# Gathering 48 up rows during the selection, so that an output group takes ten or eleven rows in place of twelve

## The chip, the core and the metric

The kernel runs on one core of a Trainium2 chip. The metric is the time of one execution on the device in microseconds, the median of several. A core has TensorE (PE, matrix products), VectorE (DVE), ScalarE (ACT), GpSimd (POOL) and SyncE (SP), which only issues transfers here. Each runs its own queue in order, and they wait for one another through semaphores.

## What is computed

One layer of a decoder: a mixer (a convolution and a gated recurrence), then PEER, a retrieval among 128 x 128 experts of one neuron each. The changed part lies in PEER: for each of 1024 tokens and 8 heads the 16 best experts are found, and the token's output is the gated sum of their value rows.

```python
s1, i1 = lax.top_k(sc[:, :, 0], PEER_TOPK)
s2, i2 = lax.top_k(sc[:, :, 1], PEER_TOPK)
cand = (s1[..., :, None] + s2[..., None, :]).reshape(t, PEER_HEADS, PEER_TOPK * PEER_TOPK)
top_s, ci = lax.top_k(cand, PEER_TOPK)
experts = (jnp.take_along_axis(i1, ci // PEER_TOPK, axis=-1) * PEER_N_KEYS
           + jnp.take_along_axis(i2, ci % PEER_TOPK, axis=-1))
gate = jax.nn.softmax(top_s, axis=-1).astype(xn.dtype)
...
u = u_tab[eb]
act = jax.nn.gelu(jnp.einsum('thkd,td->thk', u, xb), approximate=False)
return jnp.einsum('thk,thkd->td', gb * act, v_tab[eb])
```

## The kernel before

The tokens are eight tiles of 128. Six of them, the dense tiles, are computed for all experts: TensorE forms every activation (up table times tokens), and later multiplies the gated activations with the whole value table. Tiles 0 and 1, the gathered tiles, take only the experts they chose: 128 up rows and 128 value rows a token, each fetched as one gather of 128 rows of 4 KB, 512 KB. For an up row VectorE forms the dot product with the token (out in `dot`), for a value row it adds the weighted row to an accumulator in PSUM.

**Selection stage** (`select_and_activate`, L1213). It has 128 slots, one for each block of the up table. In a slot TensorE makes two units of 24 matmuls (L1370 to L1372). ScalarE takes their Gelu (L1423), and splits the next block into a high half and a scaled copy (L85, L86); GpSimd makes the low half `w_low` (L91), for the block after next, in a ring of two. SP loads blocks (L80) and stores activations (L1345).

- Slots 0 to 63 are eight turns of eight slots. In each VectorE searches one tile (`search`): 16 searches over keys, 8 over candidates, two large compares (L1582, signal `chosen`), then the softmax (L1587 to L1591), and a sum (L1595) of what GpSimd has multiplied meanwhile: 16 multiplications (L1486, here "hits"), which stand in GpSimd's queue behind the low half of slot 5 and ahead of that of slot 6.
- Slots 64 to 111 spread the gates into a dense form, on all engines, and slots 112 to 127 stand alone. In these 64 slots tile 0's 128 up rows are gathered, two a slot (L1501), and multiplied by VectorE (`take`, L1649).

**Output stage** (`combine`). It has 32 groups of four value columns. For each group SP loads gates and activations (L1760, L1763, 1.5 MB each) and four value columns of 512 KB (L1751). VectorE weighs the activations (L1900), ScalarE makes the high halves of values and weights (L1807, L1810), GpSimd the low halves (L1835, L1840), and TensorE makes six result pairs (L1791 to L1793), each of which VectorE adds up (L1935). Between these GpSimd issues twelve gathers a group (L1862). In groups 0 to 15, the first phase, eight are up rows of tile 1 (products at L1909) and four value rows of tile 0. In groups 16 to 31, the second, eight are value rows of tile 1 and four of tile 0 (L1913). Between them tile 1's dots go through a Gelu (L1814), and VectorE makes its weights (L1946). ScalarE does that Gelu by hand-written order behind the splits of group 17:

```python
body(GROUPS // 2, 0, GROUPS // 4, False)
body(GROUPS // 2 + 1, 1, GROUPS // 4, False)
if between is not None:
    between()
```

GpSimd's queue within a group sets what comes when: low halves of columns 0 and 1, copies of the row numbers (L1848 to L1854), three gathers, column 2, three gathers, column 3, six gathers. The group before must have used a row's buffer. TensorE's group starts when all eight low halves are there.

## Time and profile before

| | us |
|---|---|
| median of 3 runs | 3010.97 (3010.51 to 3011.09) |
| span of the profiled execution | 3009.2 |
| TensorE / VectorE / ScalarE / GpSimd busy | 2800.9 / 2150.3 / 1108.8 / 1745.0 |
| selection turns | about 770 to 1290 |
| spread slots, then slots alone | about 1290 to 1760, 1760 to 1895 |
| output stage | 1895 to 3009.2 |

The profiled execution is one run, looked at by the hardware profiler. Its times are of that run, and its span is 1.8 us under the median. Busy shares are averages over stages that have different limits, so each stage is read by itself: the slices give what each engine does in it, the waits say whom an engine waited for, and the timeline says in what order.

### The profile page before, as it was taken

What the parts mean: (1) busy time and instruction counts of PE and PEld (TensorE: products, weight loads), DVE (VectorE), ACT (ScalarE), POOL (GpSimd) and SP (SyncE); (2) the same over time, 40 slices, a digit from 0 to 9 for tenths busy, and PEclk for the clock granted to TensorE, in tenths of its full rate; (3) what the DMA queues carried; (4) which work ended last, traced back from release to release, by engine and by line L of the source; (5) the groups of instructions that cost most, each with busy time, mean ns of one, the idle gap of its engine ahead of it and who ended that gap; (6) DMA issues with size and microseconds to landing.
All of it is one profiled execution on the core that took longest, in us unless ns stands there. A gap on an engine that the chain in (4) does not pass through costs nothing. (4 is left out here: it accounts for less than half of the span.)

```text
span 3009.2 us, 46640 instructions
## 1 busy us (share of the span) xinstructions
PE 2800.9 (93%) x15784; PEld 1528.7 (51%) x15880; DVE 2150.3 (71%) x3988; ACT 1108.8 (37%) x1502; POOL 1745.0 (58%) x1611
## 2 busy tenths in 40 slices
PE   6998999999999999989999999589999979999997
PEld 3445754455555555556666666244444434444443
DVE  3898864211677777679999964477777768777877
ACT  4353443122444444456776743212221221212212
POOL 1333421011344444467777767588888877888884
PEclk8998998999999999999999999799999999999999
DMA  3230030111233333368878887799999998999995
GB/s 118 77 133 29 1 122 27 43 42 42 95 109 112 118 112 110 110 247 307 316 307 314 304 298 252 254 352 360 352 354 347 358 333 295 353 343 361 349 365 216
DMA packets 264822, 657.14 MB, mean 218 GB/s; under 512 B 17312, under 2 KB 115872, under 8 KB 261552
## 3 DMA queue, kind: packets, MB, share of 16 engines
q1 hardware_dynamic: 190592, 386.72, 35.7%
q0 software_dynamic: 74160, 269.52, 23.9%
q8 instruction: 41, 0.67, 0.1%
q14 instruction: 29, 0.24, 0.0%
HBM read 546.59 MB, written 110.10 MB: 218 GB/s over the span
## 5 line engine op out<-in xcount | busy, mean ns | idle before, releaser
L91 POOL TENSOR_TENSOR w_low<-w_ring,w_high 128x1024 f16<-128x1024 f32 x164 | 371.5, 2266 | 879.9 <-ACT w_ring L86 878.9
L1370 PE MATMUL psum<-region_y,w_high 128*128 128x384 f16 x2048 | 670.5, 327 | 22.0 <-POOL w_low L91 20.3
L1372 PE MATMUL psum<-region_y,w_low 128*128 128x384 f16 x2048 | 670.2, 327 | 0.0
L1371 PE MATMUL psum<-region_y,w_high 128*128 128x384 f16 x2048 | 670.1, 327 | 0.0
L1791 PE MATMUL psum<-vh,wh 128*128 128x512 bf16 x1504 | 573.9, 382 | 59.8 <-DVE region_x L1935 28.4
L1792 PE MATMUL psum<-vl,wh 128*128 128x512 bf16 x1504 | 574.1, 382 | 37.5 <-POOL wl L1840 35.7
L1793 PE MATMUL psum<-vh,wl 128*128 128x512 bf16 x1504 | 573.4, 381 | 1.7
L1807 ACT ACTIVATE vh<-w_ring 128x1024 bf16<-128x1024 f32 x128 | 135.3, 1057 | 818.6 <-DMA w_ring<-in_v_t_dram 577.1
L1935 DVE TENSOR_TENSOR region_x<-region_x,psum 128x1024 f32<-128x1024 f32 x192 | 234.0, 1219 | 149.2 <-PE psum L1793 137.7
L1791 PEld LDWEIGHTS psum<-vh,wh 128*128 128x128 bf16 x1536 | 151.0, 98 | 290.6 <-issue 70.7
L1835 POOL TENSOR_TENSOR vl<-w_ring,vh 128x1024 bf16<-128x1024 f32 x128 | 273.5, 2137 | 42.5 <-ACT vh L1807 40.0
L1423 ACT ACTIVATE ge<-psum 128x384 f32<-128x384 f32 x256 | 125.4, 490 | 448.6 <-PE psum L1372 446.8
L1370 PEld LDWEIGHTS psum<-region_y,w_high 128*128 128x128 f16 x2048 | 200.8, 98 | 152.1 <-issue 26.2
L1372 PEld LDWEIGHTS psum<-region_y,w_low 128*128 128x128 f16 x2048 | 200.9, 98 | 134.1 <-issue 2.4
L1371 PEld LDWEIGHTS psum<-region_y,w_high 128*128 128x128 f16 x2048 | 201.0, 98 | 126.7 <-issue 2.2
L1793 PEld LDWEIGHTS psum<-vh,wl 128*128 128x128 bf16 x1536 | 151.2, 98 | 183.9 <-issue 4.7
L1792 PEld LDWEIGHTS psum<-vl,wh 128*128 128x128 bf16 x1536 | 151.0, 98 | 179.0 <-issue 3.9
L1840 POOL TENSOR_TENSOR wl<-at,wh 128x768 bf16<-128x768 f32 x128 | 212.5, 1661 | 1.8 <-ACT wh L1810 1.8
L1464 ACT ACTIVATE scores<-psum 128x512 f32<-128x512 f32 x192 | 188.9, 1088 | 36.5 <-PE psum L1403 36.4
L85 ACT ACTIVATE w_high<-w_ring 128x1024 f16<-128x1024 f32 x164 | 172.9, 1054 | 71.3 <-DMA w_ring<-in_u_t_dram 50.7
L86 ACT ACTIVATE w_ring<-w_ring 128x1024 f32<-128x1024 f32 x164 | 171.7, 1047 | 0.0
L1900 DVE TENSOR_TENSOR at<-at,gt 128x768 f32<-128x768 f32 x128 | 119.6, 996 | 72.5 <-issue 37.8
(253 smaller groups left out, 4942.6 us busy)
## 6 DMA issues: line engine op xcount, KB each, us to landing
w_ring<-in_u_t_dram SPq DMA_DIRECT2D x128, 512.0 KB
w_ring<-in_v_t_dram SPq DMA_DIRECT2D x128, 512.0 KB
acts_dram<-ge SPq DMA_DIRECT2D x128, 384.0 KB
gates_dram<-scores SPq DMA_DIRECT2D x24, 2048.0 KB
gt<-gates_dram SPq DMA_DIRECT2D x32, 1536.0 KB
at<-acts_dram SPq DMA_DIRECT2D x32, 1536.0 KB
w_ring<-in_w_stream_dram SPq DMA_DIRECT2D x20, 512.0 KB, 3.5
w_ring<-in_w_q_dram SPq DMA_DIRECT2D x16, 512.0 KB, 3.4
```

The costliest lines, as they stand in the source:

```text
L85: act.activation(self.wh[:, s, :], self.wf[:, s, :], ACT.Copy, scale=WS)
L91: pool.tensor_tensor(self.wl[:, s, :], self.wf[:, s, :], self.wh[:, s, :], ALU.subtract).then_inc(self.w_lo, 1)
L1370: pe.matmul(a, uh[:, par, row], xh[:, n, cols], start=(n == 0), stop=False)
L1371: pe.matmul(a, uh[:, par, row], xl[:, n, cols], start=False, stop=False)
L1372: last = pe.matmul(a, ul[:, par, row], xh[:, n, cols], start=False, stop=(n == KC - 1))
L1464: act.activation(tile[:, u, :, at:at + 4].rearrange("p c t -> p t c"), psum[:, 4 + 2 * r + b, :].rearrange("p (t c) -> p t c", t=4), ACT.C ...
L1791: pe.matmul(a, wh[:, par, c, rows], vh[:, par, c, cols], start=(c == 0), stop=False)
L1792: pe.matmul(a, wh[:, par, c, rows], vl[:, par, c, cols], start=False, stop=False)
L1793: last = pe.matmul(a, wl[:, par, c, rows], vh[:, par, c, cols], start=False, stop=(c == CPG - 1))
L1835: pool.tensor_tensor(vl[:, par, c, :], vf[:, c % 2, :], vh[:, par, c, :], ALU.subtract).then_inc(v_lo, 1)
L1840: pool.tensor_tensor(wl[:, par, c, :], at[:, par, c, :], wh[:, par, c, :], ALU.subtract).then_inc(w_lo, 1)
L1935: dve.tensor_tensor(a, a, banks, ALU.add).then_inc(y_ok, 1)
```

## The change

In turns 1 and 2 of the selection GpSimd issues two pairs of up rows of tile 0 (in slots 1 and 2), in turns 3 to 7 four pairs (slots 1 to 4): 24 pairs, 48 rows. VectorE takes them in the same turn, between `chosen` and the softmax. The rows lie in the score tiles of turns that are over. Through the 64 slots behind, two rows a slot go on as before, so that they end tile 0 and do 48 rows of tile 1 as well. For a slot VectorE waits once for both rows in place of once for each.

In the first phase of the output stage a group then has five up rows and five value rows of tile 0, with the up rows first, and in the second eleven value rows, eight of tile 1 and three of tile 0. ScalarE's Gelu of tile 1 moves ahead of the last value column of group 16.

The buffers of the output stage's gates, activations and high value halves move into the score tile, which now outlives the selection. In the slots that stand alone SP loads gates and activations of groups 0 and 1, as four pieces each (slots 1 to 8), and in the last two slots value columns 0 and 1. VectorE's weighing of group 0 moves to the start of the stage.

```diff
+    FEW, MANY = 2, 4
+    FEW_TURNS, ALL_TURNS = 3, TB
+    AHEAD = FEW * (FEW_TURNS - 1) + MANY * (ALL_TURNS - FEW_TURNS)
...
+            def alone(s, par, j):
+
+                if j >= ALONE - 2:
+                    sp.wait_ge(u_lo, s + 1)
+                    head.load_values(sp, par, par)
+                pick(s, par, None, j)
+                if j == 1:
+                    for u in range(2):
+                        sp.wait_ge(g_st[u], 16 * (SPREAD // LOOP))
+                if 0 < j <= 2 * PIECES:
+                    head.load_piece(sp, (j - 1) // PIECES, (j - 1) % PIECES)
...
+                if n is not None and not (isinstance(n, int) and n == 0) and 1 <= j <= groups:
+                    k = j - 1
+                    if groups == FEW:
+                        taken = FEW * n - FEW
+                        after(pool, pre, 2)
+                        after(pool, sc_in, FEW)
+                    else:
+                        taken = MANY * n - (MANY * FEW_TURNS - FEW * (FEW_TURNS - 1))
+                        after(pool, sc_in, MANY)
+                    gather(taken + k, k, 2 + k, 0, SLOT_ROWS * taken)
                 if more(s):
                     ring.low(pool, par, s + 2)
...
+            def take(group, slot, seen, tile):
+
+
+                after(dve, dot_ok, group)
+                dve.wait_ge(row_in[slot], seen)
+                for j in range(SLOT_ROWS):
+                    a = row[slot * SLOT_ROWS + j]
+                    dve.scalar_tensor_tensor(out=a, in0=a, scalar=1.0, in1=xtok[tile], op0=ALU.mult, op1=ALU.mult,
+                                             accum_out=dots[:, j:j + 1]).then_inc(row_used, 1)
+                dve.wait_ge(row_used, SLOT_ROWS * group + SLOT_ROWS)
+                dve.tensor_copy(dot[:, tile, ds(SLOT_ROWS * group - SEL * tile, SLOT_ROWS)],
+                                dots[:, :]).then_inc(dot_ok, 1)
...
                 last.then_inc(chosen, 1)
 
+                if groups:
+                    take_ahead(n, groups)
                 dve.wait_ge(e_ok, n + 1)
...
+    U_ONE, V_FIRST = 5, 5
+    V_ONE, V_LAST = SEL // PHASE, SEL // PHASE - V_FIRST
...
+    SHARE_U, SHARE_V = (2, 2, 2, 2, 1, 1), (2, 2, 2, 2, 2, 1)
+    CHUNKS_U, CHUNKS_V = ((0, 3), (3, 6), (6, 8), (8, 10)), ((0, 3), (3, 6), (6, 9), (9, 11))
...
+                    if at_switch(g) and (what, c) == ("v", CPG - 1):
+                        act.wait_ge(dot_ok, PHASE)
+                        act.activation(dot[:, 1, :], dot[:, 1, :], ACT.Gelu, scale=1.0 / XS).then_inc(gelu_ok, 1)
```

GpSimd's queue in a selection turn from slot 4 on, before. `w_low` is the low half, the other row the 16 hits:

```order
143 L91 TENSOR_TENSOR w_low<-w_ring,w_high 128x1024
144 L89 REGISTER_ALU
145 L91 TENSOR_TENSOR w_low<-w_ring,w_high 128x1024
146 L1481 REGISTER_ALU
147 L1486 TENSOR_TENSOR tk_work<-tk_work,tk_bidf 128x256 x16
148 L89 REGISTER_ALU
149 L91 TENSOR_TENSOR w_low<-w_ring,w_high 128x1024
```

The same place after, in a turn of four pairs:

```order
198 L1253 ISA
199 L1579 TENSOR_TENSOR u_spare<-u_zero 128x1
200 L1580 ISA
201 L1580 COPY u_step_rows<-rows 128x2
202 L1582 REGISTER_ALU
203 L1584 TENSOR_TENSOR u_spare<-u_zero 128x1
204 L1586 DMA scores<-in_u_rows_dram,u_step_rows 128x1024 x2
205 L90 REGISTER_ALU
206 L92 TENSOR_TENSOR w_low<-w_ring,w_high 128x1024
```

A pair of gathers now stands ahead of the low half of each of slots 1 to 4; low half and hits of slot 5 keep their places.

VectorE's queue behind the two large compares, before:

```order
437 L1582 TENSOR_TENSOR tk_work<-tk_cabf,cf 128x2048 x2
438 L1587 TENSOR_REDUCE tk_es<-tk_ex 128x8
439 L1533 MEMSET tk_spare 128x1
440 L1588 RECIPROCAL tk_es<-tk_es 128x8
441 L1533 MEMSET tk_spare 128x1
442 L1591 TENSOR_TENSOR tk_sel<-tk_ex,tk_es 128x128
```

and after, in a turn of two pairs (a turn of four has the two rows for a pair four times):

```order
437 L1702 TENSOR_TENSOR tk_work<-tk_cabf,cf 128x2048 x2
438 L1624 SCALAR_TENSOR_TENSOR scores,u_dots<-scores,u_first_tok 128x1024 x2
439 L1627 COPY dot<-u_dots 128x2
440 L1624 SCALAR_TENSOR_TENSOR scores,u_dots<-scores,u_first_tok 128x1024 x2
441 L1627 COPY dot<-u_dots 128x2
442 L1709 TENSOR_REDUCE tk_es<-tk_ex 128x8
```

The products stand between the compares, whose end lets GpSimd begin the hits, and the softmax.

ScalarE's queue at the switch of the output stage (`wh` is the split of a weight block, `vh` or `scores` that of a value column, `dot` the Gelu), before:

```order
649 L1807 ACTIVATE vh<-w_ring 128x1024
650 L1810 ACTIVATE wh<-at 128x768
651 L1807 ACTIVATE vh<-w_ring 128x1024
652 L1810 ACTIVATE wh<-at 128x768
653 L1814 ACTIVATE dot<-dot 128x128
```

and after:

```order
647 L1935 ACTIVATE scores<-w_ring 128x1024
648 L1938 ACTIVATE wh<-scores 128x768
649 L1932 ACTIVATE dot<-dot 128x128
650 L1935 ACTIVATE scores<-w_ring 128x1024
651 L1938 ACTIVATE wh<-scores 128x768
652 L1935 ACTIVATE scores<-w_ring 128x1024
```

The Gelu has moved up by five splits of pairs, from behind group 17 to ahead of group 16's last column.

## Rows read from the trace of the kernel before

**Rows 1.** The slices asked for by stage; the second line names their columns.
```profile
core 0: us, PE busy (x) PEld busy (x) DVE busy (x) ACT busy (x) POOL busy (x), PEclk, DMA share, GB/s
1895.00:1928.00 33.00, 0.75 (x2) 0.43 (x4) 13.99 (x10) 11.09 (x13) 18.26 (x11) 0.50 0.91 302
1967.60:2458.50 490.90, 470.65 (x2115) 210.84 (x2160) 376.77 (x461) 106.87 (x120) 422.70 (x421) 0.99 0.96 353
2458.50:2504.50 46.00, 30.33 (x130) 13.35 (x134) 25.69 (x26) 7.37 (x9) 27.57 (x29) 0.85 0.83 289
2504.50:2963.90 459.40, 439.70 (x1986) 197.43 (x2026) 360.26 (x311) 99.72 (x112) 398.18 (x393) 1.00 0.94 345
2850.60:2882.80 32.20, 31.09 (x143) 14.00 (x144) 25.61 (x24) 7.17 (x8) 28.63 (x29) 1.00 0.97 357
1755.00:1895.00 140.00, 133.94 (x834) 80.52 (x832) 63.14 (x86) 50.64 (x71) 89.49 (x92) 0.98 0.70 243
```

**Rows 2.** The waits between 770 and 1260: engine, for whom, us, times, longest.
```profile
PE psum L1370 <- POOL w_low L91: 16.5, 7, 2.4
```

**Rows 3.** Timeline of one selection turn: start, us, engine, line, operation, idle before.
```profile
913.36 2.13 POOL L91 TENSOR_TENSOR w_low<-w_ring,w_high 128x1024 f16<-128x1024 f32 x1 [5.67 <-ACT w_ring L86]
...
938.00 4.22 DVE L1582 TENSOR_TENSOR tk_work<-tk_cabf,cf 128x2048 f32<-128x2048 f32 x1
...
944.89 2.13 POOL L91 TENSOR_TENSOR w_low<-w_ring,w_high 128x1024 f16<-128x1024 f32 x1 [4.82 <-ACT w_ring L86]
...
946.97 11.04 POOL L1486 TENSOR_TENSOR tk_work<-tk_work,tk_bidf 128x256 f32<-128x256 f32 x16
...
947.03 0.81 DVE L1591 TENSOR_TENSOR tk_sel<-tk_ex,tk_es 128x128 f32<-128x128 f32 x1
...
957.97 2.13 POOL L91 TENSOR_TENSOR w_low<-w_ring,w_high 128x1024 f16<-128x1024 f32 x1
```

**Rows 4.** Timeline of the output stage, GpSimd, ScalarE and VectorE.
```profile
2538.17 1.65 POOL L1840 TENSOR_TENSOR wl<-at,wh 128x768 bf16<-128x768 f32 x1
...
2853.22 0.94 POOL L1862 DMA_INDIRECT region_y<-in_v_t_dram,step_rows  x1 [0.30 <-issue]
...
2874.28 1.06 ACT L1807 ACTIVATE vh<-w_ring 128x1024 bf16<-128x1024 f32 x1 [19.44 <-DMA w_ring<-in_v_t_dram]
...
2875.41 2.14 POOL L1835 TENSOR_TENSOR vl<-w_ring,vh 128x1024 bf16<-128x1024 f32 x1
...
2962.22 1.64 POOL L1840 TENSOR_TENSOR wl<-at,wh 128x768 bf16<-128x768 f32 x1
...
2990.23 1.22 DVE L1935 TENSOR_TENSOR region_x<-region_x,psum 128x1024 f32<-128x1024 f32 x1
...
2995.41 1.22 DVE L1935 TENSOR_TENSOR region_x<-region_x,psum 128x1024 f32<-128x1024 f32 x1
```

**Rows 5.** Timeline where a product and a low half meet, VectorE and GpSimd.
```profile
1311.58 1.22 DVE L1649 SCALAR_TENSOR_TENSOR tk_work<-tk_work,tk_sc 128x1024 f32<-128x1024 f32 x1
...
1311.86 2.93 POOL L91 TENSOR_TENSOR w_low<-w_ring,w_high 128x1024 f16<-128x1024 f32 x1 [9.67 <-ACT w_ring L86]
```

**Rows 6.** The waits from 1800 to the end.
```profile
POOL vl L1835 <- ACT vh L1807: 40.0, 15, 8.1
...
PE psum L1792 <- POOL wl L1840: 35.7, 1, 35.7
```

**Rows 7.** Timeline at the head of the output stage, VectorE and GpSimd.
```profile
1914.97 6.35 DVE L1900 TENSOR_TENSOR at<-at,gt 128x768 f32<-128x768 f32 x4
...
1926.69 0.90 POOL L1848 TENSOR_TENSOR spare<-zero 128x1 f32<-128x1 f32 x1
```

**Rows 8.** Timeline at the switch of phases, VectorE and GpSimd.
```profile
2466.52 3.56 DVE L1900 TENSOR_TENSOR at<-at,gt 128x768 f32<-128x768 f32 x4 [4.60 <-issue]
...
2481.67 0.29 DVE L1946 TENSOR_TENSOR weight<-dot,row_gate 128x128 f32<-128x128 f32 x1 [11.59 <-ACT dot L1814]
...
2489.40 0.20 POOL L1860 TENSOR_TENSOR spare<-zero 128x1 f32<-128x1 f32 x1 [11.11 <-DVE psum L1913]
```

More of the change, by code:

```diff
@@ L316, in hybrid_block @@
         dot = sb(top, "dot", [P, GATHERED, SEL], F32)
+        scores = sb(top, "scores", [P, TB, HP, NK], F32)
+        head = Head(sems, scores, gates, acts, v_t, buffers[0])
+        with ExitStack() as inner:
+            queries(nc, inner, sb, sems, psum, xh, xl, ring_q, w_q, ring_u, u_t, keys, scores)
         with ExitStack() as ctx:
[L318 to L320 removed]
@@ L1299, in select_and_activate, with slots @@
     EXP_IN = 19
-    def slots(eng, pick, spread, between=None):
+    def slots(eng, pick, spread, between=None, unroll=None, few=None, last=None):
         for j in range(PICK):
             pick(j, j % 2, 0, j)
-        with eng.Fori(1, TB) as n:
-            for j in range(PICK):
-                pick(PICK * n + j, j % 2, n, j)
+        for start, end, body in (((1, TB, pick),) if few is None else (
+                (1, FEW_TURNS, few), (FEW_TURNS, ALL_TURNS, pick))):
+            with eng.Fori(start, end) as n:
+                for j in range(PICK):
+                    body(PICK * n + j, j % 2, n, j)
         if between is not None:
@@ L1513, in load_iota, with take_ahead, take_next, search @@
                 pool.wait_ge(step, STEPS * TB)
-                pool.dma_start(xtok, normed[0, :, :]).then_inc(iota_in, 16)
-                gather(0, 0)
-                gather(1, 1)
+                pool.dma_start(xtok[1], normed[1, :, :]).then_inc(iota_in, 16)
+                gather_next(0, 0, 0)
+                gather_next(1, 1, 0)
             pool.memset(zero[:, :], 0.0).then_inc(zero_ok, 1)
             pool.wait_ge(zero_ok, 1)
-            slots(pool, pick, spread, load_iota)
+            slots(pool, pick, spread, load_iota, few=few, last=last)
         @blk.vector
         def _(dve):
-            def search(n):
+            def take(group, slot, seen, tile):
[8 more added lines that the diff above has]
+                                dots[:, :]).then_inc(dot_ok, 1)
+            def take_ahead(n, groups):
+                if groups == FEW:
+                    taken = FEW * n - FEW
+                else:
+                    taken = MANY * n - (MANY * FEW_TURNS - FEW * (FEW_TURNS - 1))
+                for k in range(groups):
+                    first = 1 if k < FEW else FEW_TURNS
+                    take(taken + k, 2 + k, 32 * n - 32 * (first - 1), 0)
+            def take_next(q, slot, turn, tile):
+                seen = 32 * turn + (32 if slot < 2 else 32 * ALL_TURNS)
+                take(q + AHEAD, slot, seen, tile)
+            def search(n, groups):
                 done = [0]
@@ L1711, in combine, with used, seen, column @@
     sq_ok, rms_ok, rs_ok, o_ok, stored = (sems(f"f_{n}") for n in ("sq", "rms", "rs", "out", "stored"))
-    ORDER = [j for i in range(TWO) for j in (2 * i, 2 * i + 1, ONE + i)]
-    assert len(ORDER) == BOTH == O and ONE == 2 * TWO
+    def used(g, of_u):
+        return N_U * g if of_u else N_V * g + (N_U - N_V) * PHASE
+    def seen(g, j):
+        return 16 * g + 16 if j < N_U else 16 * g + 16 - 16 * PHASE
+    def column(of_u, j):
+        kind, k = (PLAN_U if of_u else PLAN_V)[j]
+        return k + (U_ONE if of_u else V_ONE) if kind == "first" else k
+    def at_switch(g):
+        return isinstance(g, int) and g == PHASE
     def is_first(g):
@@ L1718, in split_order @@
     def split_order(g):
-        order = [(what, c) for c in range(CPG) for what in ("v", "w")]
-        return sorted(order, key=lambda o: o[0]) if is_first(g) else order
+        return [(what, c) for c in range(CPG) for what in ("v", "w")]
     v_rows = v_t.rearrange("c p n -> (c p) n")
@@ L1728, in total, with groups @@
         return acc[t] if t < GATHERED else h_acc[:, t, :]
-    def groups(eng, body, between=None):
+    def groups(eng, body):
         body(0, 0, 0, True)
@@ L1935, in add @@
                     dve.tensor_tensor(a, a, banks, ALU.add).then_inc(y_ok, 1)
-                    take(g, 2 * q, of_u)
-                    take(g, 2 * q + 1, of_u)
+                    share = SHARE_U if of_u else SHARE_V
+                    for j in range(sum(share[:q]), sum(share[:q + 1])):
+                        take(g, j, of_u)
                     if isinstance(g, int) and g == GROUPS - 1 and q >= 2:
                         finish(q - 2)
-                if of_u:
-                    dve.wait_ge(row_used, BOTH * g + BOTH)
-                    dve.tensor_copy(dot[:, 1, ds(ONE * g, ONE)], dots[:, :]).then_inc(dot_ok, 1)
             def weights(i):
@@ L1947, in weights @@
                 dve.wait_ge(weight_ok, i + 1)
+            weigh(0, 0, 0)
             weights(0)
```

296 lines of the change are left out of this document (174 added, 122 removed).

## The prediction

> **What bounds the kernel now.** I read the profile from the whole to the place. The slices by stage come first [rows 1]: in each, what TensorE does against the length of the stretch, since only time in which it stands can be won, and only a longer stretch on its path can cost any. The gap between selection and output (1895 to 1928) has 0.75 of 33 us busy, at a granted clock of 0.50 (1.2 GHz); the output groups 470.65 of 490.9 and, with the step after the switch, 439.70 of 459.4; the switch between the two phases of the output stage 30.33 of 46.0. Then I asked of each stretch, the selection too, which wait ends last.
>
> *Selection.* TensorE's own waits there are 16.5 us in 7 times for GpSimd's w_low, 2.4 us a turn [rows 2]. The timeline of one turn shows why [rows 3]. GpSimd, in one queue, does the low half of slot 5 at 944.89, then the 16 hit multiplications (946.97, 11.04 us), and only then, at 957.97, the low half for which TensorE's next turn waits. So the hits stand on TensorE's path, and whatever lengthens them lengthens the turn. VectorE ends its two large compares at 942.22 (938.00 and 4.22) and has about 1 us of work until the hits are done at 958.0. The change puts its new work into that hole.
>
> *Output groups.* In the group shown, 32.2 us of the second phase [rows 1], GpSimd has no wait but those of issue: 12 gathers at 1.24 us (0.94 and 0.30), eight low halves of 2.14 and 1.65, and small ones [rows 4]. TensorE has 31.09 us of work in it [rows 1]; six result pairs 5.18 us apart, as at the end of the last group where nothing else limits (2990.23 to 2995.41), are 30.9 to 31.1 us, and I take 30.9 [rows 4]. The DMA engines are at 0.97 with 357 GB/s. So GpSimd and the DMA are both full at 32.2, and TensorE has about 1.3 us of slack. Between the last low halves of two groups, the first phase has 15 steps in 490.9 us, 32.7 each [rows 1]; the second has 13 from 2539.8 to 2963.9, 32.6 each [rows 4].
>
> **The change part by part.** The sum starts from the profiled execution, 3009.2 us; the runs' median is 1.8 us above it.
>
> *1. 24 pairs of up rows taken during the selection: +41 us.* Turns 1 and 2 get two pairs each, turns 3 to 7 four. Each pair costs GpSimd about 3.3 us of index copies and two gathers. These stand ahead of the low half of slots 1 to 4, where GpSimd waits 5.67 us for ScalarE [rows 3]. That wait is the cover of the gathers, and I cost them at nothing; without it their 3.3 us would stand ahead of the low half in each of 24 slots, up to 79 us in all. On VectorE a pair is two products of 1.22 us and a copy [rows 5], four pairs about 12 us with their waits, in a hole of 15.8 us. Each holds the engine for some 1.15 us of its 1.22. By the hole alone that is free. But the hole is where GpSimd multiplies. Where a product of two SBUF operands on VectorE meets a GpSimd tensor operation, one waits for the other whole: GpSimd's low half that started at 1311.86, under a product that ended at 1312.8, took 2.93 us where 2.13 is usual [rows 3, 5]. The small product at 947.03 took 0.81, one hit's length, so the two engines take turns and VectorE does not wait for all 16. Per turn of four pairs: 942.2 to 944.9 holds two products, the other six meet the low half and the hits and each holds GpSimd for 1.15 us, 6.9, plus 0.4 for the copies, 7.3 us. Per turn of two pairs: two products meet it, 2.5 us. The last hit is that much later, and TensorE already waits behind it. 5 x 7.3 + 2 x 2.5 = 41.5, taken as 41. Bounds: 0, if the products slip between the hits without holding them; 55, if all eight products hold it and VectorE's chain (44 us of search, 20 of hits and products, 5 of the sum) becomes the turn. I take the middle mechanism since the rows show the full wait.
>
> The trace shows these waits in whole instructions [rows 3, 5]. The Trainium skill (SBUF — State Buffer, "Who interferes with whom") says the same of a VectorE operation with two SBUF inputs against GpSimd: the shared port pair is an exclusive lock, held for the whole instruction. It speaks against placing these products beside the hits, and by it the sum has the 41; by idle time alone it would be 0.
>
> *2. The first gate, activation and value blocks loaded in the last 16 slots: +2.* Eight pieces of 0.79 MB and two value columns go on SP's queue behind the stores. The stretch now moves 243 GB/s at share 0.70 [rows 1]; with 0.79 MB a slot of 7.8 us it is near 340. The up-table loads of the next slots stand behind them on SP. TensorE stands for 6.1 of the 140 us now [rows 1]; I take a third more, +2, since the transfers still fit, and as bounds 0 and 12, that is three times as much standing (1.5 us for each of eight slots).
>
> *3. Head of the output stage: -12.* Before, the stage begins at about 1895 and waits for loads that are issued only then; VectorE starts to weigh at 1914.97, and GpSimd ends the last low half at 1926.7, for which TensorE waited 35.7 us [rows 6, 7]. Now the first columns, gates and activations lie there, and GpSimd starts at about 1896.4: eight low halves at 2.13 and 1.64 are 15.1, plus 4 to 7 for the eight weighings and the copy that meet them (a set of four took 6.35 there and 3.56 elsewhere [rows 7, 8]), so 1916 to 1918, some 10 us earlier. Ten gathers in place of twelve give 2.5 more, and group 1, whose low halves hang on GpSimd's queue alone, starts at about 1955.6 in place of 1967.6 [rows 1]. Bounds -6 and -20.
>
> *4. Groups: -38.5.* GpSimd's 32.2 loses two gathers in the first phase (29.7) and one in the second (31.0); TensorE's 30.9 then ends last in the first, and the two tie in the second. The bytes fall from 11.5 MB to 10.5 and 11.0, at 357 GB/s 29.4 and 30.8 us, so the DMA is no longer first in one phase and ties in the other. With some jitter I take 31.1 and 31.5: 15 x 1.6 + 13 x 1.1 = 24 + 14.5. Bounds -48 (30.9 and 31.0) and 0.
>
> *5. The switch: -17.* TensorE stalls because VectorE's weights wait 11.59 us for a Gelu that ScalarE does behind all of group 17's splits, and GpSimd then waits 11.11 for VectorE [rows 8]. With the up rows first in a group, the dots are complete in the middle of group 15 and the Gelu stands before the last column of group 16. The step 2458.5 to 2504.5 becomes 33 (31.4 and 1.6 for the weights and the copy), -13; the next, 35.3, becomes 31.5, -4. Bounds -10 and -19.
>
> *6. Tail.* One product less behind the last result, -1.3 [rows 4].
>
> Sum: 41 + 2 - 12 - 38.5 - 17 - 1.3 = -25.8; 3009.2 - 25.8 = 2983.4, and with the 1.8 above the execution 2985.
>
> **The rivals.**
> *A. The hole is free after all: 2944.* Nothing of the 41 is paid. For it speaks the 15.8 us of idle time; against it every row in which two-operand work of both engines meets.
> *B. Loads set the pace, slower: 3027.* The first value column of a group stands on SP behind 3.1 MB of gates and activations; in the group shown ScalarE split it at 2874.28, just over 1 us before GpSimd made its low half at 2875.41 [rows 4]; in 15 cases, two of them at the head, GpSimd waited for such a split, 40.0 us in all [rows 6]. If its landing moves with the group and not with the gathers, part 4 gives nothing and the step after the switch stays: 2985 + 38.5 + 4 = 3027. Without part 4 the rest is +12.7, so over 28 steps the change is slower if a group gains under 0.45 us. Against it: the column shares the DMA with gathers, and these are what is taken away.
> *C. The pieces delay the up loads: 2997.* 1.5 us in each of eight slots, or as much lost again at the head because the gathers of group 0 delay the columns of group 1.
>
> The slices put the output groups at 345 to 357 GB/s [rows 1]. The Trainium skill (SBUF — State Buffer, "A bandwidth-pool intuition that's wrong (but worth ruling out)") gives HBM to one core about 358 GB/s; by that figure, as an estimate, the second phase cannot be under 30.8 us a group, and what would remain of rival B is its latency.
>
> **How the numbers follow.** Forecast 0.57, with a range of its own of 2970 to 3000; A 0.18; C 0.12; B 0.13. Two runs of this kernel can be told apart at about 0.2%, 6 us. Faster than 3005: the forecast, A and nearly all of C less a little at their edges, 0.81. Within 6 us: the upper edges, 0.07. Slower: most of B, 0.12. The range takes in A and C and leaves out B: 2942 to 3008.
>
> **What would show it.** Part 1: the selection turns grow by about 7.3 us in turns 3 to 7, the hits of a turn from 11.0 to about 18, the product at VectorE reads 1.8 to 3.2 us there, and TensorE's wait for w_low in the selection from 16.5 to near 58; turns that don't grow mean A. Part 2: TensorE idle in the 16 slots grows by no more than a few us. Part 3: the idle time of TensorE at the head falls from 35.7 to about 24. Parts 4 and 5: steps of 31.1 and 31.5, GpSimd with small waits in the first phase, no 11 us waits at the switch. Steps that stay at 32.6 with ScalarE waiting for the value column mean B. The prediction is wrong in its sign if the steps stay while the turns grow.

## The result, and the profile after

The changed kernel takes 3004.85 us (median of 12 runs, 2994.94 to 3020.46), the kernel before, in 12 runs beside them, 3013.39 (3010.51 to 3020.2). The ratio is 0.9966, with a 95% interval of 0.995 to 0.9982: faster by 0.3%, where 0.9% was forecast. The time lies inside the wide range of 2942 to 3008, which took in rivals A and C, and outside the forecast's own 2970 to 3000. The profiled execution of the changed kernel has a span of 3009.8 us, 0.6 more than that of before. Its run took 3011.68 us, 6.8 above the median of its 12. The sums below are made between these two profiles, since only they can be split by stage, so the 8.5 us between the medians do not show in them.

| stretch | before | after | change | forecast |
|---|---|---|---|---|
| last hit of turn 0 to last hit of turn 7 | 460.1 | 491.1 | +31.0, with turn 0 +31.8 | +41 |
| last hit to last low half of group 0 | 640.8 | 630.8 | -10.0 | -10 and pieces +2 |
| from there to group 1's | 40.8 | 36.8 | -4.0 | -2 |
| 15 steps of the first phase | 490.9 | 490.2 | -0.7 | -24 |
| the step of the switch | 46.0 | 31.1 | -14.9 | -13 |
| the 14 steps behind it | 459.4 | 459.3 | -0.1 | -14.5 and -4 |
| the end | 45.3 | 43.9 | -1.4 | -1.3 |

The slices by stage, after: the slots alone, the step of the switch, the first phase and the second, for the lines of [rows 1]:

```profile
core 0: us, PE busy (x) PEld busy (x) DVE busy (x) ACT busy (x) POOL busy (x), PEclk, DMA share, GB/s
...
1790.00:1925.00 135.00, 131.51 (x807) 78.37 (x805) 51.58 (x83) 49.50 (x70) 79.00 (x91) 0.99 0.86 297
...
2475.50:2506.60 31.10, 31.10 (x145) 14.07 (x144) 25.86 (x23) 7.16 (x8) 28.18 (x28) 1.00 0.96 350
1985.30:2475.50 490.20, 468.43 (x2157) 209.59 (x2158) 341.17 (x388) 107.62 (x121) 386.82 (x392) 1.00 0.89 321
2506.60:2965.90 459.30, 440.20 (x2020) 196.72 (x2018) 340.67 (x295) 100.24 (x112) 380.01 (x379) 1.00 0.91 333
```

GpSimd's busy time in the first phase fell from 422.70 to 386.82 us, and the DMA engines from a share of 0.96 at 353 GB/s to 0.89 at 321. Both limits that the prediction had named gave way, and the 15 steps stayed at 32.7 us on the mean (30.6 to 35.9). TensorE's busy time, 468.43 us, is as before. So something else took over.

The waits name it. The first fence has GpSimd's in the output groups (1984 to 2966), the second ScalarE's and VectorE's from 1800 to the end:

```profile
POOL vl L1959 <- ACT scores L1935: 93.5, 25, 7.0
POOL region_y L1998 <- issue: 67.8, 238, 1.2
```

```profile
ACT scores L1935 <- DMA w_ring<-in_v_t_dram: 777.1, 123, 23.3
...
DVE scores L2035 <- DMA scores<-acts_dram: 109.7, 30, 6.8
```

GpSimd's wait for the high half of a value column was 40.0 us in 15 times before [rows 6], of these 27.1 in 13 in the groups. It is now 93.5 in 25, and VectorE waits 109.7 us for activations. The timeline of one group shows the chain, SyncE first:

```profile
2226.92 4.03 SPq L367 DMA_DIRECT2D w_ring<-in_v_t_dram  x2
2231.63 0.38 SPq L351 DMA_DIRECT2D scores<-gates_dram  x1
2232.19 6.37 SPq L355 DMA_DIRECT2D scores<-acts_dram  x1
```

```profile
2258.32 1.06 ACT L1935 ACTIVATE scores<-w_ring 128x1024 bf16<-128x1024 f32 x1 [22.31 <-DMA w_ring<-in_v_t_dram]
```

```profile
2252.19 0.94 POOL L1998 DMA_INDIRECT w_high<-in_v_t_dram,step_rows  x1 [0.30 <-issue]
2259.46 2.13 POOL L1959 TENSOR_TENSOR vl<-w_ring,scores 128x1024 bf16<-128x1024 f32 x1 [6.33 <-ACT scores L1935]
```

GpSimd ends its tenth gather at 2253.1 and then stands for 6.33 us. The column that it wants was issued at 2239.11 and landed 19.2 us later (that is the answer for the transfers of this one issue):

```profile
L367 SPq DMA_DIRECT2D w_ring<-in_v_t_dram x1: 346/346/346, 2239.1 to 2239.1; - x1
...
DMA to landing us min/median/max: 19.2/19.2/19.2
```

Ahead of it on the same queue were the 3.1 MB of gates and activations issued from 2231.63 on. The columns issued just ahead of these took 3.6 and 3.9 us.

The kernel before has the same chain, with hardly any wait in it. In a group at about the same time SyncE issues the first column at 2219.25, GpSimd wants it 17.2 us later, and begins its low half after 18.2 us:

```profile
2237.43 2.14 POOL L1835 TENSOR_TENSOR vl<-w_ring,vh 128x1024 bf16<-128x1024 f32 x1 [0.99 <-ACT vh L1807]
```

So it is in all groups of the two traces. In each of 29 groups SyncE issues the next group's first column as soon as GpSimd has made the low half of the third (0.2 us behind it; in three groups of the changed kernel 0.5 to 0.7). Before, GpSimd wanted it 17.4 us after the issue (median) and began its low half after 17.9. In the changed kernel it wants it after 14.0 us in the first phase, about 15.3 in the second, and begins after 18.0. From there to the next issue stand three gathers and the low halves up to the third column, 14.5 us in the group before the one shown (2224.60 to 2239.11); with the 18.0 that is nearly the step of 32.7. The saved gathers stood between the issue and the low half, so they became a wait for the first column, and the group stayed as long as it was.

In the selection, one turn after, VectorE and GpSimd (to be set beside [rows 3]):

```profile
1079.19 3.15 DVE L1624 SCALAR_TENSOR_TENSOR scores<-scores,u_first_tok 128x1024 f32<-128x1024 f32 x1
...
1086.33 1.87 DVE L1627 COPY dot<-u_dots 128x2 f32 x1
1088.33 1.62 DVE L1624 SCALAR_TENSOR_TENSOR scores<-scores,u_first_tok 128x1024 f32<-128x1024 f32 x1
...
1089.88 1.73 DVE L1624 SCALAR_TENSOR_TENSOR scores<-scores,u_first_tok 128x1024 f32<-128x1024 f32 x1
```

```profile
1085.78 2.40 POOL L92 TENSOR_TENSOR w_low<-w_ring,w_high 128x1024 f16<-128x1024 f32 x1 [4.53 <-ACT w_ring L87]
1088.14 14.95 POOL L1568 TENSOR_TENSOR tk_work<-tk_work,tk_bidf 128x256 f32<-128x256 f32 x16
1103.05 4.21 POOL L92 TENSOR_TENSOR w_low<-w_ring,w_high 128x1024 f16<-128x1024 f32 x2
```

The 16 hits take 14.95 us in place of 11.04. Four products run beside them (the other four were done before: the compares end 6.5 us ahead of the low half of slot 5, where in [rows 3] it was 2.7), each of about 1.7 us in place of 1.22. In turns 1 and 2, with four products, the hits took 11.0 and 12.0 us. But the turn grew by more than the hits: from 65.3 to 71.5 us (two of the seven turns took 66.9 before). The waits of the selection and the slices behind the hits show the rest:

```profile
PE psum L1442 <- POOL w_low L92: 32.4, 6, 6.5
```

```profile
1102.00:1104.00 2.00, 0.00 (x0) 0.00 (x0) 0.87 (x1) 1.10 (x1) 2.00 (x3) 0.72 0.00 0
1104.00:1106.00 2.00, 0.59 (x2) 0.28 (x3) 2.00 (x1) 0.00 (x0) 2.00 (x2) 0.50 0.00 0
1106.00:1108.00 2.00, 2.00 (x8) 0.96 (x7) 1.60 (x2) 0.00 (x0) 1.26 (x1) 0.50 0.67 223
1108.00:1110.00 2.00, 2.00 (x9) 0.99 (x8) 1.92 (x11) 0.00 (x0) 0.00 (x0) 0.57 0.10 39
1110.00:1112.00 2.00, 2.00 (x14) 1.22 (x13) 2.00 (x15) 0.30 (x1) 0.00 (x0) 1.00 0.00 0
```

TensorE's wait grew from 2.4 us [rows 2] to 6.5, and it comes back at a granted clock of 0.50 (1.2 GHz): eight or nine matmuls in 2 us in place of 14, for about 4 us, so 2 us more are lost. Before, the granted clock stayed at 1.00 behind the 2.4 us in this turn and in four others of the seven. Behind the hits at 814.73 and at 1077.46 it fell there too (the last line), and these are the two turns of 66.9 us:

```profile
958.00:960.00 2.00, 0.00 (x0) 0.00 (x0) 1.96 (x1) 1.97 (x3) 2.00 (x2) 1.00 0.23 92
960.00:962.00 2.00, 1.66 (x11) 1.02 (x12) 2.00 (x1) 2.00 (x2) 1.61 (x2) 1.00 0.59 213
...
1092.00:1094.00 2.00, 2.00 (x8) 0.90 (x7) 1.51 (x6) 0.69 (x1) 1.11 (x1) 0.50 0.63 229
```

At the head and the switch, after, VectorE (beside [rows 7, 8]):

```profile
1928.41 6.93 DVE L2035 TENSOR_TENSOR scores<-scores 128x768 f32<-128x768 f32 x4 [9.68 <-PEq L1393]
...
2479.04 3.56 DVE L2035 TENSOR_TENSOR scores<-scores 128x768 f32<-128x768 f32 x4 [0.24 <-DMA scores<-acts_dram]
2482.53 0.28 DVE L2086 TENSOR_TENSOR weight<-dot,row_gate 128x128 f32<-128x128 f32 x1
```

The weighing begins with the stage, the loads being there, though it takes longer beside GpSimd (6.93 us against 3.56 at the switch), and the weights at the switch wait for nothing, where it was 11.59 us.

### The profile page after: what moved, and what is told of

It is laid out like the page before. It is cut to its first block and busy times, and to the rows that moved or that the text cites. A ratio compares the mean times of both kernels' runs of the same rounds, so it can differ in the third digit from the quotient of the medians.

```text
span 3009.8 us, 47031 instructions
## 1 busy us (share of the span) xinstructions
PE 2812.2 (93%) x15880; PEld 1531.5 (51%) x15880; DVE 2175.0 (72%) x4012; ACT 1109.9 (37%) x1502; POOL 1777.5 (59%) x1683
## 5 line engine op out<-in xcount | busy, mean ns | idle before, releaser
L1916 PE MATMUL psum<-scores,wh 128*128 128x512 bf16 x1536 | 584.1, 380 | 68.1 <-POOL wl L1964 46.2
L1918 PE MATMUL psum<-scores,wl 128*128 128x512 bf16 x1536 | 583.5, 380 | 0.0
L1935 ACT ACTIVATE scores<-w_ring 128x1024 bf16<-128x1024 f32 x128 | 135.2, 1057 | 793.2 <-DMA w_ring<-in_v_t_dram 777.1
L1959 POOL TENSOR_TENSOR vl<-w_ring,scores 128x1024 bf16<-128x1024 f32 x128 | 275.5, 2152 | 96.3 <-ACT scores L1935 94.8
L1916 PEld LDWEIGHTS psum<-scores,wh 128*128 128x128 bf16 x1536 | 150.5, 98 | 263.4 <-DVE region_x L2077 49.0
L1918 PEld LDWEIGHTS psum<-scores,wl 128*128 128x128 bf16 x1536 | 150.6, 98 | 182.4 <-issue 1.9
L2055 DVE SCALAR_TENSOR_TENSOR psum<-region_y,weight,psum 128x1024 f32<-128x1024 f32 x176 | 226.2, 1285 | 11.0 <-DVE psum L2055 4.2
L1964 POOL TENSOR_TENSOR wl<-scores,wh 128x768 bf16<-128x768 f32 x128 | 212.8, 1663 | 0.0
L2035 DVE TENSOR_TENSOR scores<-scores 128x768 f32<-128x768 f32 x128 | 123.2, 1024 | 119.4 <-DMA scores<-acts_dram 109.7
L86 ACT ACTIVATE w_high<-w_ring 128x1024 f16<-128x1024 f32 x164 | 172.8, 1054 | 93.5 <-DMA w_ring<-in_u_t_dram 73.0
## 6 DMA issues: line engine op xcount, KB each, us to landing
scores<-acts_dram SPq DMA_DIRECT2D x30, 1536.0 KB, 21.3
```

The costliest lines, as they stand in the source:

```text
L1916: pe.matmul(a, wh[:, par, c, rows], vh[:, par, c, cols], start=(c == 0), stop=False)
L1918: last = pe.matmul(a, wl[:, par, c, rows], vh[:, par, c, cols], start=False, stop=(c == CPG - 1))
L1959: pool.tensor_tensor(vl[:, par, c, :], vf[:, c % 2, :], vh[:, par, c, :], ALU.subtract).then_inc(v_lo, 1)
L1964: pool.tensor_tensor(wl[:, par, c, :], at[:, par, c, :], wh[:, par, c, :], ALU.subtract).then_inc(w_lo, 1)
L2055: dve.scalar_tensor_tensor(out=acc[tile], in0=row[j], scalar=weight[:, tile, ds(at, 1)], in1=acc[tile], op0=ALU.mult, op1=ALU.add).then_in ...
```

## The experiments

All times are medians of 4 runs, where no other number is given, beside runs of the kernel before on the same chip; the ratio is to these. The kernel before took between 3013.3 and 3018.1 us in the four sets, so a difference of some 5 us between experiments of different sets says nothing.

### 1. The dot products read the token from PSUM

The token row is copied once into PSUM banks 4 and 5, which are free until slot 64. Gathers, products and their places stay.

```diff
+            in_psum = psum[:, 4:6, :].rearrange("p a n -> p (a n)")
...
-                    dve.scalar_tensor_tensor(out=a, in0=a, scalar=1.0, in1=xtok[tile], op0=ALU.mult, op1=ALU.mult,
+                    dve.scalar_tensor_tensor(out=a, in0=a, scalar=1.0, in1=xtok[tile] if token is None else token,
+                                             op0=ALU.mult, op1=ALU.mult,
...
-                    take(taken + k, 2 + k, 32 * n - 32 * (first - 1), 0)
+                    take(taken + k, 2 + k, 32 * n - 32 * (first - 1), 0, in_psum)
```

> The changed kernel, with the token row also copied once into PSUM banks 4 and 5 by VectorE after the first selection, and the selection's dot products reading it from there, so that each has one operand in SBUF and one in PSUM. All 48 rows are still gathered and multiplied at the same places. Theory (the products cost because two-SBUF-operand products of VectorE and GpSimd's hit products slow each other): the hits return from 15.0 to 11.0 us a turn, the waits behind GpSimd's low half from 6.5 to about 2.4 us, TensorE keeps its full clock behind them, turns return from 71.5 to 65.3 us, and the selection gives back all of its 31.8 us: about 2973 us against 3004.9. Rival (the gathers or VectorE's longer queue cost, whatever the operands): turns stay at 71.5 us and the time within 3 us of 3004.9. Half of each: only the hits shorten, turns of 67 to 68 us.

2964.73 us (2963.85 to 2976.21), ratio 0.9849 (0.9822 to 0.9877). The hits are back at 11.0 us in every turn, beside products of 1.22 us. Turns are 65.3 us (and twice 66.9, as before):

```profile
1143.06 1.22 DVE L1626 SCALAR_TENSOR_TENSOR scores<-scores,psum 128x1024 f32<-128x1024 f32 x1
...
1144.20 1.22 DVE L1626 SCALAR_TENSOR_TENSOR scores<-scores,psum 128x1024 f32<-128x1024 f32 x1
```

```profile
1142.95 11.04 POOL L1568 TENSOR_TENSOR tk_work<-tk_work,tk_bidf 128x256 f32<-128x256 f32 x16
```

So the whole of the selection's price was where the second operand lay; 24 pairs of gathers and 48 products cost nothing otherwise. The Trainium skill (SBUF — State Buffer, "Who interferes with whom") has this rule too: a VectorE instruction with at most one SBUF input, outside the two-port modes, doesn't contend with GpSimd. This trace agrees, 11.04 us of hits beside the products against 14.95. The last 8 us of the 40 that were won did not come from the selection: the groups' steps average 32.2 us in its profile, in place of 32.7, with 80 us of waits for the value column in place of 94. In experiment 4, with the group code of the changed kernel in the first phase, they are 31.9 there, so a part can be what differs from run to run. It was not tried.

### 2. The gates and activations of the next group, both behind the second column

```diff
-                if not ahead:
-                    sp.wait_ge(w_lo, CPG * g - CPG)
-                    head.load_gates(sp, g, par)
-                    head.load_acts(sp, g, par)
...
+                for c in range(CPG):
+                    if not (is_first(g) and c < 2):
+                        sp.wait_ge(v_lo, CPG * g + (c - 1))
+                        head.load_values(sp, CPG * g + c, c % 2)
+                    if not is_first(g) and not last:
+                        if c == 1:
+                            sp.wait_ge(w_lo, CPG * g)
+                            head.load_gates(sp, g + 1, 1 - par)
+                        if c == 1:
+                            head.load_acts(sp, g + 1, 1 - par)
```

> The changed kernel, with the 3.1 MB of gates and activations of group g+1 issued by SyncE behind the second value column of group g instead of ahead of the first value column of group g+1. Theory (the groups kept their 32.7 us because value column 0 and the gates and activations arrive behind each other late in each group, so that GpSimd's saved gathers became a wait for the column, 4.0 us a group against 1.1 before): the wait falls to about 1 us, steps of 30.5 to 31.5 us, so 28 steps give back 35 to 60 us: 2945 to 2970 us. Rival (the DMA rate as a whole sets the step, whatever the order): steps stay 32.5 to 32.8 us and the time within 5 us of 3004.9; the wait moves to the columns 2 and 3. Slower is possible too: columns 2 and 3 come late behind the 3.1 MB, steps of 34 us, 3040 us.

3080.01 us (3072.71 to 3084.87), ratio 1.0221 (1.0194 to 1.0249). The case named last came, and larger: steps of 34.1 us in the first phase and 35.3 behind the switch. GpSimd's wait grew instead of falling; in the group below it is for column 2, which now stands behind the 3.1 MB.

```profile
POOL vl L1967 <- ACT scores L1943: 121.4, 29, 6.7
```

```profile
2246.28 2.13 POOL L1967 TENSOR_TENSOR vl<-w_ring,scores 128x1024 bf16<-128x1024 f32 x1 [3.64 <-ACT scores L1943]
```

The theory's simple form, that earlier is better, is wrong. What it shows is that the place of these two transfers alone moves the time by 75 us, and that here too the column behind both of them comes late.

### 3. The same, one transfer behind the second column and one behind the fourth

Of the edit of experiment 2, the activations' condition is `c == 3`.

> The changed kernel, with the gates of group g+1 issued behind the second value column of group g and its activations behind the fourth, ahead of group g+1's first column. Load-order theory: columns 2 and 3 wait less than in early_loads, column 0 still stands behind 1.6 MB in place of 3.1 MB; steps of 30.5 to 32 us, 2945 to 2985 us. DMA-rate rival: within 5 us of 3004.9.

2968.13 us (2963.7 to 2969.92), ratio 0.9845 (0.9825 to 0.9866). The same bytes, rows and work as the changed kernel, 37 us less. The first phase's steps are 31.1 us, one like the other, the second's 31.4: the values forecast for part 4. The waits of the groups, and the slices of most of the two phases:

```profile
ACT scores L1943 <- DMA w_ring<-in_v_t_dram: 344.3, 33, 13.1
ACT scores L1943 <- PE psum L1926: 313.3, 29, 12.5
```

```profile
1984.50:2482.50 498.00, 495.23 (x2252) 225.41 (x2301) 369.50 (x411) 112.41 (x129) 437.53 (x418) 1.00 0.96 338
2513.90:2922.60 408.70, 404.58 (x1838) 182.51 (x1874) 316.53 (x273) 91.77 (x104) 366.49 (x352) 1.00 0.96 343
```

GpSimd no longer waits for ScalarE at all in these groups; ScalarE waits for TensorE to free its buffers; and TensorE is busy for 495.23 of 498.00 us. TensorE is the bound. So the late column was what held the changed kernel's groups at 32.7 us. In the issue rows the activations take 0.384 us on SyncE's queue (median of 29), where in the changed kernel, right behind the gates, they took 5.71:

```profile
L355 SPq DMA_DIRECT2D scores<-acts_dram x29: 4531/5710/7310, 2000.0 to 2918.1; - x29
```

```profile
L355 SPq DMA_DIRECT2D scores<-acts_dram x29: 383/384/1177, 1997.8 to 2873.9; - x29
```

From issue to landing the activations' median falls from 21.3 to 10.6 us.

### 4. The Gelu of the second tile at its old place

```diff
-                    if at_switch(g) and (what, c) == ("v", CPG - 1):
-                        act.wait_ge(dot_ok, PHASE)
-                        act.activation(dot[:, 1, :], dot[:, 1, :], ACT.Gelu, scale=1.0 / XS).then_inc(gelu_ok, 1)
...
+            def activate():
+                act.wait_ge(dot_ok, GROUPS // 2)
+                act.activation(dot[:, 1, :], dot[:, 1, :], ACT.Gelu, scale=1.0 / XS).then_inc(gelu_ok, 1)
```

> The changed kernel, with ScalarE's Gelu of the second tile's dots put back where it stood before the change, behind the conversions of group 17. Theory: the step of the switch returns from 31.1 to about 46 us and the time rises by 15 us to about 3020; the first and second phases stay. Rival (the earlier Gelu gained nothing of its own, and what fell at the switch comes from fewer rows queued there): the time rises by under 5 us.

3004.6 us (2995.37 to 3010.97, 10 runs), ratio 0.9965 (0.9949 to 0.9981): the changed kernel's time, to 0.3 us. Yet the step of the switch is 42.7 us, and VectorE's weights wait for the Gelu again:

```profile
2483.05 0.29 DVE L2089 TENSOR_TENSOR weight<-dot,row_gate 128x128 f32<-128x128 f32 x1 [13.76 <-ACT dot L1941]
```

The other steps of this profile are shorter: 31.9 in place of 32.7 in the first phase, 32.4 in place of 32.8 in the second. The first phase comes ahead of the edit, so nothing in the edit explains that part; the changed kernel's own runs lie 25 us apart. By the time the rival's number came, by the step the theory's, so this one does not decide; experiment 6 has the same edit where no load is late.

### 5. Both cures together

Experiments 1 and 3 in one kernel.

> tok_psum and split_loads together on the changed kernel. Each alone gave back 40 and 37 us of 3004.9. Theory (two separate causes in two separate stages): selection turns 65.3 us and group steps 31.1 and 31.5 us, so 31.8 and 40 to 44 us add up: 2925 to 2935 us. Rival (tok_psum's gain beyond the 31.8 us of the selection was already part of the groups' gain, or the chip's clock gives less): 2935 to 2945 us. Over 2950 us would mean that the two gains share a cause.

2937.77 us (2932.24 to 2941.75, 5 runs), ratio 0.9753 (0.9739 to 0.9767): 67 us under the changed kernel and 2.5% under the one before. The two gains add up (40.1 and 36.7 are 76.8 alone, 67.1 together; the difference of 9.7 is near the 8 us that experiment 1 won outside the selection). The median is in the rival's range; the profiled run, the fastest, in the theory's. Its turns are 65.3 us (two of them 66.9, as before), its steps 31.1, and TensorE again is busy for nearly all of the first phase:

```profile
1952.60:2449.70 497.10, 494.51 (x2255) 225.37 (x2304) 367.21 (x411) 112.17 (x128) 437.50 (x418) 1.00 0.96 339
```

### 6. The old Gelu, where nothing is late

The edit of experiment 4 on the kernel of experiment 5.

> both_fixes, with the second tile's Gelu behind the conversions of group 17, where it stood before the change. In gelu_old the switch's step was 42.7 us against 31.1, yet the time was that of the changed kernel, since its other steps were shorter by as much. Theory (there the loads were late and set the pace, so that a stall at the switch let them catch up; here nothing is late): the stall costs its whole length, 10 to 14 us above both_fixes. Rival (the steps' difference there was chance and the switch costs nothing either way): within 4 us of both_fixes.

2954.07 us (2953.88 to 2955.53), ratio 0.9803 (0.9787 to 0.9819). That is 16.3 us above experiment 5, a little more than the 10 to 14 expected. The switch's step is 44.4 us and the next 33.5. So the switch's gain is real, of the size forecast (17), and in the changed kernel it did not show in the median.

### 7. The kernel before with the loads of experiment 3

Twelve rows a group, nothing gathered ahead; SyncE issues the next group's gates behind column 1 and its activations behind column 3.

```diff
-            def body(g, par, half, of_u):
...
+            def body(g, par, half, of_u, last=False):
+                for c in range(CPG):
+                    column(g, c)
...
+                        if c == (3 if is_first(g) else 1):
...
+                            load_gates(g + 1, 1 - par)
+                        if c == 3:
+                            load_acts(g + 1, 1 - par)
```

> The kernel before, with the gates of the next group issued behind the second value column and its activations behind the fourth; twelve rows a group, no rows gathered ahead, Gelu and head as before. Theory (before, GpSimd's own work set the step and the loads were late by only 1.1 us a group): steps fall by 0.5 to 1 us in each of 30, to 31.8 to 32.3 us, 2985 to 3000 us against 3013. Rival (the load order was the whole of the 32.7 us and the two rows fewer were worth nothing): steps of 31.1 us and about 2965 us.

3018.46 us (3014.25 to 3021.38, 10 runs), ratio 1.0019 (1.001 to 1.0029). A miss: not faster at all. GpSimd's wait for value columns did fall, from 27.1 us to 3.0 in the groups, and the steps are 32.5 and 32.7 us, 0.2 and 0.1 less than before, where 0.5 to 1 was expected.

```profile
POOL vl L1850 <- ACT vh L1822: 3.0, 7, 0.8
```

With twelve rows GpSimd and the DMA (0.97 at 349 GB/s in 1980 to 2880) end last whatever the order. The 5.1 us lost are not in the groups. The edit also puts the load of the token rows, for which VectorE waits at the head, behind group 1's gates and activations: VectorE waits for it 26.94 us in place of 16.82, and group 1 starts at 1974.9 in place of 1967.6. From there to the end this profile is 4.1 us shorter than that of the kernel before.

```profile
1922.48 1.23 DVE L1968 COPY psum<-xtok 128x1024 f32<-128x1024 f32 x1 [26.94 <-DMA xtok<-normed_dram]
```

So each half is worth little alone: the whole change gave 8.5 us with the old order of loads, the new order about 4 with twelve rows, in the groups and by one profile, and the two together gave 45.3 (3013.4 to 2968.1), with the 31.8 of the selection paid.

### 8. The head without its early loads

The kernel of experiment 5; the first two groups' columns, gates and activations are loaded once the output stage begins.

```diff
-                if 0 < j <= 2 * PIECES:
-                    head.load_piece(sp, (j - 1) // PIECES, (j - 1) % PIECES)
...
-                if j >= ALONE - 2:
-                    sp.wait_ge(u_lo, s + 1)
-                    head.load_values(sp, par, par)
```

> both_fixes, with nothing of the first two blocks loaded during the selection stage: SyncE loads the two value columns, then group 0's gates and activations in the same pieces, then two columns and group 1's pieces, once the output stage begins. Theory (the head's 14 us came from these loads): 10 to 15 us above both_fixes, all between the last slot and group 0's low half. Rival (the early pieces took as much from the stage that carried them, in late rows or weights): within 3 us of both_fixes.

2954.28 us (2952.86 to 2957.42), ratio 0.9806 (0.9789 to 0.9823): 16.5 us above experiment 5. Group 0's last low half is at 1927.9 in place of 1915.7, and its step to group 1 is 39.7 in place of 36.8, together 15 us, all at the head. The stage begins at the same time in both (1895.6 and 1895.8), so the early pieces take nothing that shows from the slots that carry them.

### 9. and 10. A pause in the kernel before

Nothing is gathered ahead and VectorE has no product in the turn; behind the hits GpSimd makes 28, or 14, additions of one element a row.

```diff
                     last.then_inc(found, 1)
+                    after(pool, paused, n)
+                    for i in range(28):
+                        last = pool.tensor_tensor(pause[:, i:i + 1], zero[:, :], zero[:, :], ALU.add)
+                    last.then_inc(paused, 1)
```

> The kernel before, with 28 additions of one element a row on GpSimd behind the hit products of each of the 8 selection turns: about 0.14 us each back to back, 3.9 us, as long as the hits grew in the changed kernel, but with no gathered row and no product on VectorE. Theory (TensorE, made to wait 6.3 us in place of 2.4 us, comes back at a lower granted clock and loses about 2 us more): turns of 71 us in place of 65.3, selection longer by 40 to 46 us over 7 or 8 turns, granted clock near 0.50 for some 4 us behind the stall. Rival (the clock fell for another reason, such as the work of VectorE beside it): turns of 69.2 us, about 31 us over 8 turns, and the clock stays at 1.00.

> The same with 14 additions, about 2 us, so a stall of about 4.4 us. If the clock loss grows with the stall from 2.4 us on: turns of 68 to 68.5 us. If a stall of this length leaves the clock alone: 67.3 us, 16 us over 8 turns.

28 additions: 3061.86 us (3055.43 to 3066.85), ratio 1.0146 (1.0115 to 1.0176). The pause is 4.10 us, the turns 71.1 to 71.7, as in the changed kernel, and the clock behaves as there:

```profile
1111.95 4.10 POOL L1492 TENSOR_TENSOR u_pause<-u_zero 128x1 f32<-128x1 f32 x28
```

```profile
1116.00:1118.00 2.00, 0.00 (x0) 0.00 (x0) 1.52 (x9) 0.19 (x1) 2.00 (x2) 0.59 0.00 0
1118.00:1120.00 2.00, 1.60 (x6) 0.76 (x7) 2.00 (x12) 0.00 (x0) 2.00 (x2) 0.50 0.37 98
1120.00:1122.00 2.00, 2.00 (x8) 0.98 (x7) 2.00 (x18) 0.00 (x0) 0.20 (x1) 0.50 0.43 164
```

14 additions: 3046.1 us (3042.76 to 3050.37), ratio 1.0093 (1.0063 to 1.0122). A pause of 2.08 us, a longest wait of 4.4, and turns of 68.6 to 69.0 (70.1 where they were 66.9), a little more than the 68 to 68.5 expected, with the clock falling to 0.50 in every turn. In the five turns that had kept their clock before, a turn grows by the pause and another 1.5 us (14 additions) or 2.2 (28), and in the changed kernel by the longer hits and 2.2. So the clock is lost whatever makes TensorE stand, without a product or a gathered row too. The standing 2.4 us cost only themselves in these five turns, and 1.6 us more in the other two; what tells the two apart is not known. The selection's +31.8 is then, a turn of eight products, 3.9 us of longer hits and about 2 us of clock (0.6 in the one that had lost 1.6 before).

### 11. The gates behind the third column, the activations behind the fourth

Experiment 3 with `c == 2` for the gates: 4 us earlier than in the changed kernel, the activations at their place.

> The changed kernel, with the gates of group g+1 issued behind the third value column of group g and its activations behind the fourth: the bytes ahead of the next group's first column are those of the changed kernel less what has landed by then, and columns 2 and 3 of the group have nothing ahead of them. Theory (what counts is how many of the 3.1 MB still stand ahead of the first column when it is asked for): between split_loads and the changed kernel, steps of 31.3 to 32.3 us, 2970 to 2995 us. Rival (what helped in split_loads was only that the two transfers don't follow each other): as split_loads, 2968 us.

2970.92 us (2967.81 to 2972.16), ratio 0.9837 (0.9809 to 0.9865). Its steps are 31.6 us in the first phase and 31.2 in the second. It is within 3 us of experiment 3 and just at the theory's lower end, so the two readings are not told apart. What is shown: moving 1.5 MB past one column is enough. The activations' issue is again 0.384 us (median), and GpSimd's wait for ScalarE is gone from the list of its waits.

## Why the prediction failed, step by step

- **Part 1, the selection, +41 (measured +31.8).** The mechanism held in its kind, and experiment 1 shows it: two SBUF operands against GpSimd. The size was off twice: four products of eight met the hits where six were counted, 3.9 us of hits where 7.3 was taken; and TensorE's loss of clock, 2 us a turn, was not in the sum at all. The forecast of 58 us of waits for w_low was 32.4. Rival A's idle hole was not free here, though with the token in PSUM it is.
- **Part 2, the pieces, +2.** They cost nothing that can be seen: TensorE is busy 131.51 of 135 us there, and rival C did not come.
- **Part 3, the head, -12 (measured -14.0).** Right, and TensorE's wait there fell from 35.7 to 23.7 us, as forecast; experiment 8 puts it at 16.5.
- **Part 4, the groups, -38.5 (measured about -1). This step failed.** It took the two limits at which the trace stood, GpSimd's queue and the DMA's rate, lowered both, and let TensorE follow. Rival B is what came: the first value column, behind 3.1 MB on SyncE's queue, landed 19.2 us after its issue, whatever GpSimd had been spared. The argument used against B, that the column shares the DMA with the gathers that are taken away, did not hold: the DMA's share fell to 0.89, and GpSimd began the column's low half 18.0 us after its issue, where it had been 17.9. Other profiles with the old order gained more than this one, but under half of the forecast: over all 29 steps but the switch's it is -1 us here, -15 in experiment 1 and -18 in experiment 4, where -42.5 was forecast. The row for it was read: ScalarE split that column only 1 us before GpSimd wanted it [rows 4], and it was given 0.13. The numbers of the step, 31.1 and 31.5, were those of a kernel whose loads are on time: 31.1 and 31.4 in experiment 3. B's own time, 3027, was 22 us too slow: 9 of it are the size of part 1, 7 that the profiled run lies above the median, the rest small terms. The floor of 30.8 us for the second phase, drawn from 358 GB/s, was not reached: the phase runs at 31.4 us in experiment 3 with TensorE as the bound. Nor is that rate a ceiling over short stretches: between 2101.25 and 2112.50 the kernel before moved 410 GB/s.
- **Part 5, the switch, -17 (measured -14.9 for the step and -1.3 for the next).** Right as a step, and worth 16.3 us in experiment 6. In the changed kernel its median did not depend on it (experiment 4).
- **Part 6, the tail, -1.3 (measured -1.4).** Right.

With the sizes as measured, the forecast for a kernel on time is the prediction's 2985 less 9 for part 1, 2 for part 2 and 2 for part 3, 2972, against 2968.13 in experiment 3. That the groups' term was right for another kernel does not mend it for this one. And that the change came out faster at all is luck in the sizes: with the selection's term as forecast, 9 us more, its median would lie at that of the kernel before.

What stays open: why the changed kernel's runs lie 25 us apart; whether the column behind the 3.1 MB is late for their bytes or because the two large transfers follow each other directly (that SyncE's queue is held 5.7 us by the second issue delays the issue of the column by at most 0.7 us, in three groups of 29); why two of seven waits of 2.4 us bring the clock down; where the last 8 us of experiment 1 come from.

## What to carry to other kernels

When a step takes work from the engine that ends last, look for the row in which a load arrived just before that engine asked for it: that load may be the next bound. Here the order on its queue told when it landed, and not the share of the DMA engines. Count how long after its issue it is wanted: if the work that you take away stands between the two, nothing is won. Put a large transfer where the small one that is wanted next is not behind it, and two large ones not back to back; then test the order and the saving together, since each alone may give little. Before VectorE's work is put beside GpSimd's, count its SBUF operands: one moved to PSUM took 32 us off here.

## What was not expected of the hardware

- The second of two transfers of 1.5 MB each, issued back to back on SyncE, held SyncE's queue for 5.71 us (median of 29), where it takes 0.384 with one value column between them.
- Behind a wait of 2.4 us TensorE's granted clock fell to 0.50 in two of seven turns and stayed at 1.00 in five; with a pause of 2.08 us more on GpSimd it fell in all seven.
- Moving two of a group's transfers, at the same bytes, gave anything between 2968 and 3080 us.
